# Layer 1's stick-breaking tails as one-pass products of split values, and unit 5 as a split unit

### What is the reference?

```python
def stick_breaking(q, k, v, bias, q_pos, k_pos):
    z = (jnp.einsum('bqhd,bkhd->bhqk', q, k).astype(F32) * (SB_HEAD_DIM ** -0.5)
         + bias.astype(F32)[None, :, None, None])
    valid = k_pos[None, :] < q_pos[:, None]
    log_beta = jax.nn.log_sigmoid(z)
    log_rest = jnp.where(valid, log_beta - z, 0.0)
    tail = lax.cumsum(log_rest, axis=3, reverse=True) - log_rest
    w = jnp.where(valid, jnp.exp(log_beta + tail), 0.0)
    return jnp.einsum('bhqk,bkhd->bqhd', w, v.astype(F32))
...
    h = x @ p['w_in']
    u_a, q_b, k_b, v_b, q_c, k_c, v_c, g_c = jnp.split(h, list(np.cumsum(SPLITS)[:-1]), axis=-1)
```

### Which lines change?

In layer 1 the softplus values are cut into a high half (ScalarE, over the retention state's buffer `SR`) and a low half (VectorE, over the other part of `ZT`), and the tails become one-pass products, by block of 128 columns over all four heads in three banks, with the samples in a fourth. They move from behind unit 9 to behind unit 11; `SR` is loaded after them, and its scaling moves from unit 9 to unit 14. Unit 5 of layer 1 becomes a split unit. In split units of the input matrix the products come in three runs of eight (high by high, high by low, low by high) in place of tile by tile, and the wait for the low weights stands before the third run only. The retention's inner products and key transposes move from unit 13 to 15. In layer 1 ScalarE's evacuation of the first S5 half and the third correction move ahead of the last three tiles of x. In layer 0 the turn of the S5 matrix moves from behind unit 4 into unit 5, and the value transposes come ahead of the first S5 readout.

```diff
 SPLIT = [i for i in range(N_IN, UNITS) if not UP <= i < UP + RAW_UP]
-EARLY = [list(range(8, 20)), list(range(6, 20))]
+EARLY = [list(range(8, 20)), list(range(5, 20))]
 SPLITS = [EARLY[L] + SPLIT for L in range(DEPTH)]
...
 EARLY_MOVED = [(9, 10, 14, 16), (4, 5, 11, 13)]
-EARLY_AT = ["ABCDABCDAEFA", "ABCDABCDABDEFA"]
+EARLY_AT = ["ABCDABCDAEFA", "DABCDABCDABDEFA"]
 SRING = 4
...
        "out": 17, "rt": 17, "yt": 17, "gmean": 18, "rms": 18, "gvar": 18},
-      {"b0": 2, "b1": 3, "ss": 4, "tab": 4, "sc": 5, "c0": 6, "logs": 6, "vbt": 8, "srg": 9,
-       "c1": 10, "tails": 9, "glu": 13, "inner": 13, "kt": 13, "values": 14, "sv": 15, "rsq": 15, "vt": 16,
+      {"b0": 2, "b1": 3, "ss": 4, "tab": 4, "sc": 5, "c0": 6, "logs": 6, "vbt": 8, "srg": 14,
+       "c1": 10, "tails": 11, "glu": 13, "inner": 15, "kt": 15, "values": 14, "sv": 15, "rsq": 15, "vt": 16,
        "rt": 16, "yt": 16, "out": 17, "vb": 16, "gmean": 18, "rms": 18, "gvar": 18}]
...
         Z, SPL = ZT[:, 0], ZT[:, 1]
+        spl_lo = at("spl_lo", [P, 1600], over=("ZT", 1600), dt=F32R)
         here[0] += 4 * (SRING * 8 * P - 3200)
...
+        spl_hi = at("spl_hi", [P, 1600], over=("SR", 0), dt=F32R)
         zgs = [at("zg0", [P, KT, GB], over=("SR", 0)), at("zg1", [P, KT, GB], over=("hb", 2 * T))]
...
         rms2 = at("rms2", [P, 2, T], over=("sqt", 0))
+        tails_r = at("tails_r", [P, 2, P], over=("sqt", 2 * T), dt=F32R)
         ysb = at("ysb", [P, 2, 256], over=("sqt", 0))
...
                         pages(L, "kpool", i - 4, 4)
-                    if i == 8:
+                    if L == 0 and i == 8:
                         sp.dma_start(SR[:], A["sret"][L]).then_inc(S("ld_sr"), 16)
...
                         pages(L, "vpool", i - 13, 4)
+                    if L > 0 and i == 16:
+                        need(sp, "sbs", L, 4)
+                        sp.dma_start(SR[:], A["sret"][L]).then_inc(S("ld_sr"), 16)
                     if i == UP + N_UP // 2 and L + 1 < DEPTH:
...
-            def tile8(L, i, out, rhs, ready=None):
+            def tile8(L, i, out, rhs, ready=None, between=None):
...
                         ready(k)
+                    if between and k == 2:
+                        between(L)
                     ins = mm(out, ring[:, ring_slot(n), k], rhs(k), start=(k == 0), stop=(k == 7))
...
                 n, wh = L * UNITS + i, we_hi[early_home(L, i)]
-                wait_low(pe, L, i)
+                pe.wait_ge(S("w_hi"), split_count(L, i))
+                if i == EARLY[L][0]:
+                    pe.wait_ge(S("x_hi"), L * (KT + 2) + 2)
+                for k in range(8):
+                    mm(out, wh[:, k], xe_hi[:, k], start=(k == 0), stop=False)
                 for k in range(8):
...
                         pe.wait_ge(S("x_lo"), L * (KT + 2) + 1 + k // (KT // 2))
-                    wl = ring_lo[:, ring_slot(n), k]
-                    mm(out, wh[:, k], xe_hi[:, k], start=(k == 0), stop=False)
                     mm(out, wh[:, k], xe_lo[:, k], start=False, stop=False)
-                    ins = mm(out, wl, xe_hi[:, k], start=False, stop=(k == 7))
+                wait_low(pe, L, i)
+                for k in range(8):
+                    ins = mm(out, ring_lo[:, ring_slot(n), k], xe_hi[:, k], start=False, stop=(k == 7))
                 E.did(ins, "used")
...
+                if L == 0:
+                    pe.wait_ge(S("ld_cst"), 16)
                 need(pe, "cf", L, 1)
...
+            def sb_tails_split(L):
+                need(pe, "spl", L, 2)
+                banks = [claim(4 + b, "zsub", L, b + 1) for b in range(3)]
+                outs = [b.rearrange("p (h c) -> p h c", h=HEADS) for b in banks]
+                parts = [s[:, 0:HEADS * DEC].rearrange("p (h c) -> p h c", c=DEC) for s in (spl_hi, spl_lo)]
+                tri, ones = tails_r[:, 0], tails_r[:, 1]
+                for b in range(3):
+                    for s in parts:
+                        ins = mm(outs[b], tri, s[:, :, b * P:(b + 1) * P], start=(s is parts[0]),
+                                 stop=(b != 1 and s is parts[1]))
+                    if b == 1:
+                        for s in parts:
+                            ins = mm(outs[b], ones, s[:, :, SEQ:DEC], start=False, stop=(s is parts[1]))
+                    E.did(ins, "sbs")
+                bank = claim(3, "zsub", L, 4)
+                for s in (spl_hi, spl_lo):
+                    s0, s1 = s[:, 4 * DEC:4 * DEC + 32], s[:, 4 * DEC + 32:4 * DEC + 64]
+                    mm(bank[:, 0:64], tri, s[:, 4 * DEC:4 * DEC + 64], start=(s is spl_hi), stop=False)
+                    ins = mm(bank[:, 0:32], ones, s1, start=False, stop=(s is spl_lo))
+                E.did(ins, "sbs")
             def sb_tails(L):
...
                         tile8(L, i, out, lambda k: x[:, k],
-                              (lambda k: need(pe, "x", L, k + 1)) if i == RAW else None)
-                    if L == 0 and i == at_["tb"]:
-                        pe.wait_ge(S("ld_cst"), 16)
-                        s5_turn_b(L)
+                              (lambda k: need(pe, "x", L, k + 1)) if i == RAW else None,
+                              s5_turn_b if L == 0 and i == at_["tb"] + 1 else None)
                     if i == at_["b0"]:
...
                         s5_b(L, 1)
+                    if L == 0 and i == at_["vbt"]:
+                        vb_transposes(L)
                     if i == at_["c0"]:
                         s5_c(L, 0)
-                    if i == at_["vbt"]:
+                    if L > 0 and i == at_["vbt"]:
                         vb_transposes(L)
...
                     if i == at_["tails"]:
-                        sb_tails(L)
+                        sb_tails_split(L) if L > 0 else sb_tails(L)
                     if i == at_["glu"]:
...
                         correction(1)
+                    if L > 0 and t == 4:
+                        correction(2)
+                        s5_evac(L, 0)
                     if L == 0 and t == 2:
                         s5_turns_up(0, 0)
-                if AT[L]["b0"] < RAW:
-                    s5_evac(L, 0)
-                correction(2)
                 if L == 0:
+                    correction(2)
                     neg_c(0)
...
                         upper_early(L)
+                        if L > 0:
+                            split_hi_early(L, 5)
                     if i + EARLY_BY in EARLY[L] and i not in EARLY_MOVED[L]:
                         split_hi_early(L, i + EARLY_BY)
-                    if i == at_["c1"]:
+                    if L > 0 and i == 9:
+                        E.did(nc.scalar.copy(tails_r[:], cst[:, CONSTS.index("tri"):CONSTS.index("ones") + 1]))
+                        need(act, "spl", L, 1)
+                        E.did(nc.scalar.copy(spl_hi[:], SPL[:]), "spe")
+                    if i == (at_["c1"], 12)[L]:
                         need(act, "zmin", L, 1)
...
+            def sb_low(L):
+                need(dve, "spe", L, 2)
+                E.did(tt(spl_lo[:], SPL[:], spl_hi[:].bitcast(F32), ALU.subtract), "spl")
+            def sb_third_parts(L):
+                Z3 = Z[:, 0:HEADS * DEC].rearrange("p (h c) -> p h c", c=DEC)
+                for b in range(3):
+                    need(dve, "sbs", L, b + 1)
+                    part = Z3[:, :, b * P:(b + 1) * P]
+                    E.did(tt(part, part, ps[:, 4 + b].rearrange("p (h c) -> p h c", h=HEADS), ALU.subtract), "zsub")
+                need(dve, "sbs", L, 4)
+                E.did(tt(Z[:, 4 * DEC:4 * DEC + 64], Z[:, 4 * DEC:4 * DEC + 64], ps[:, 3, 0:64], ALU.subtract), "zsub")
+                E.settle()
+                E.did(ts(Z[:], Z[:], 0.0, None, ALU.min), "zmin")
             def sb_third(L):
...
                     lower_early(L, 1)
+                    split_lo_early(L, 5)
                     split_lo_early(L, 6)
...
                     split_lo_early(L, 11)
+                    sb_low(L)
                     split_lo_early(L, 12)
-                    sb_third(L)
                     s5_skip(L, 1)
+                    sb_third_parts(L)
                     split_lo_early(L, 13)
...
                     split_lo_early(L, 15)
+                    sb_out(L)
+                    split_lo_early(L, 16)
                 ret_inner(L)
...
                 else:
-                    split_lo_early(L, 16)
-                    sb_out(L)
                     conv_prev(L)
```

### What does the profiler show before the change?

The page is one execution under the profiler, slowest core; times in us unless marked ns, Lnnn a source line. Parts: engine busy times, 40 slices in busy tenths (PEclk is TensorE's granted clock), DMA queues, the critical chain, the costliest instruction groups (busy, mean ns, idle before and its releaser), DMA issues.

```text
span 655.6 us, 14247 instructions
## 1 busy us (share of the span) xinstructions
PE 647.7 (99%) x5418; PEld 617.9 (94%) x5418; DVE 547.2 (83%) x1160; ACT 431.2 (66%) x737; POOL 122.2 (19%) x160
## 2 busy tenths in 40 slices
PE   8999999999999999999999999999999999999997
PEld 6789989999999999999987998999999999999996
DVE  7899989889998988789578896898999898874653
ACT  6878578777666666645848853976867666653343
POOL 0060020230222221200227020104022222220011
PEclk9999999999999999999999999999999999999999
DMA  8776534665674556553457572475666465556401
GB/s 320 240 284 223 190 103 153 240 156 196 210 254 154 201 184 193 194 191 130 162 176 242 188 221 105 133 255 145 224 200 212 145 212 180 184 195 199 163 37 66
DMA packets 43206, 122.33 MB, mean 187 GB/s; under 512 B 5570, under 2 KB 15202, under 8 KB 42626
## 3 DMA queue, kind: packets, MB, share of 16 engines
q1 hardware_dynamic: 40754, 115.68, 51.8%
q0 software_dynamic: 1088, 4.11, 2.7%
q10 hardware_dynamic: 1296, 1.63, 0.7%
HBM read 115.79 MB, written 5.61 MB: 185 GB/s over the span
## 4 chain that ended last, share of the span: by engine, by line
PE 92%; DVE 3%; SPq 1%; DMA 1%; ACT 1%; issue 1%; DVEq 0%; ACTq 0%
PE ps L491 19%; PE ps L492 19%; PE ps L493 19%; PE ps L567 5%; PE ps L515 4%; PE ps L516 4%; PE ps L517 4%; PE ps L484 2%; PE ps L501 2%; PE ps L500 2%; PE ps L504 2%; DMA ring<-in_units 1%; PE ps L1012 1%; PE ps L1008 1%; PE ps L1007 1%
## 5 line engine op out<-in xcount | busy, mean ns | idle before, releaser
L1731 DVE TENSOR_TENSOR w_lo<-ring,w_hi 128x1024 fp32r<-128x1024 f32 x144 | 176.4, 1227 | 28.9 <-ACT w_hi L1080 27.4
L1080 ACT CAST w_hi<-ring 128x1024 fp32r<-128x1024 f32 x144 | 150.0, 1043 | 56.4 <-PE ps L493 53.5
L491 PE MATMUL ps<-x_hi,w_hi 128*128 128x264 f32 x608 | 172.5, 284 | 0.0
L492 PE MATMUL ps<-x_lo,w_hi 128*128 128x264 f32 x608 | 172.2, 283 | 0.0
L493 PE MATMUL ps<-x_hi,w_lo 128*128 128x264 f32 x608 | 172.1, 283 | 0.0
L492 PEld LDWEIGHTS ps<-x_lo,w_hi 128*128 128x128 f32 x608 | 114.6, 188 | 0.0
L491 PEld LDWEIGHTS ps<-x_hi,w_hi 128*128 128x128 f32 x608 | 114.5, 188 | 0.0
L493 PEld LDWEIGHTS ps<-x_hi,w_lo 128*128 128x128 f32 x608 | 114.0, 187 | 0.0
L491 PE MATMUL ps<-hff_hi,w_hi 128*128 128x264 f32 x352 | 100.2, 285 | 0.0
L493 PE MATMUL ps<-hff_hi,w_lo 128*128 128x264 f32 x352 | 99.9, 284 | 0.0
L492 PE MATMUL ps<-hff_lo,w_hi 128*128 128x264 f32 x352 | 99.7, 283 | 0.0
(11 more groups left out here) (424 smaller groups left out, 1370.7 us busy)
## 6 DMA issues: line engine op xcount, KB each, us to landing
ring<-in_units SPq DMA_DIRECT2D x187, 512.0 KB, 3.7
kv<-in_kpool SPq DMA_DIRECT2D x32, 128.0 KB, 2.3
kv<-in_vpool SPq DMA_DIRECT2D x32, 128.0 KB, 2.5
SR<-in_sret SPq DMA_DIRECT2D x2, 1024.0 KB, 6.0
out_rsample<-SR POOLq DMA_DIRECT2D x2, 1024.0 KB, 5.8
out_kv<-hb ACTq DMA_DIRECT2D x2, 528.0 KB, 4.7
VBC<-v_rows POOLq DMA_DIRECT2D x8, 128.0 KB, 3.2
out_y<-x SPq DMA_DIRECT2D x3, 264.0 KB, 2.1
```

Source lines behind the costliest of these rows:

```text
L491: mm(out, wh, hi, start=start, stop=False)
L492: mm(out, wh, lo, start=False, stop=False)
L1080: E.did(nc.scalar.copy(w_hi[:, split_slot(i)], ring[:, ring_slot(n)]), "w_hi")
L1731: E.did(tt(w_lo[:, slot], ring[:, ring_slot(L * UNITS + i)], w_hi[:, slot].bitcast(F32), ALU.subtract), "w_lo")
```

### How long did it take before?

| | before |
|---|---|
| time, median of 3 | 657.22 us (657.08 to 657.38) |
| profiled execution | 657.35 us, span 655.6 us |
| TensorE busy, share of span | 647.7 us, 99% |
| VectorE busy | 547.2 us, 83% |
| ScalarE busy | 431.2 us, 66% |
| chain that ended last, TensorE's share | 92% |
| layer 1, 359.6 to 400.0 us: VectorE busy | 37.7 of 40.4 us (11.59 + 4.17 + 21.92 in three windows) |
| granted TensorE clock | 0.998 of full speed |

### Did it help?

Change in run time: +0.44%.

The changed kernel takes 659.51 us (median of 6 runs, 659.1 to 661.76) against 657.15 us before (656.66 to 657.59): ratio 1.0044, 95% interval 1.0034 to 1.0055. It is slower, and lies just above the range. The profiled execution took 661.76 us, the longest of the six.

A forecast was written before the change was run, and what follows sets the result against it. The prediction took TensorE to bound layer 1's input stage. Layer 1 losing about 1.0 us and layer 0 gaining about 0.7 us gave +0.3 us, 657.5 us, range 654.6 to 659.3.

The forecast's parts named there:

- The step that failed: Layer 1's second S5 readout: TensorE waits until about 379.6 us; 1.1 us gained against 2.1 us of tails, 1.0 us lost.
- The two terms of the sum: Layer 1: TensorE's second S5 readout comes 1.1 us earlier; the new tails, still to do, take an estimated 2.1 us.
- the sum for layer 1: Layer 1 around the second S5 readout: 1.1 us gained against 2.1 us to do, a loss of about 1.0 us.
- Unit 5: Layer 1's input stage: splitting unit 5 takes TensorE from 3.83 to 2.92 us, 0.9 us less, not expected to be seen.
- The slower way that the prediction named: VectorE's added low halves, estimated 3 us, delay unit 13, rotary step and retention: 1.5 us more, 659.0 us; slower 0.26.
- Layer 0: Transposes fill TensorE's 0.63 us wait for the first S5 half, the moved step matrix a little more: about 0.7 us gained.

### Why was the prediction wrong?

It forecast 657.5 us, 0.3 us over the kernel before and within the noise; measured are 659.5 us, and 660.0 us in a second session against 656.8 us before. That TensorE would come early to the second S5 readout and wait there was foreseen; what that wait does to the work behind it was not.

- *The main cause.* The tails, 4.1 us of TensorE's work, stood just before the second S5 readout of layer 1, and VectorE needed that time to finish the second S5 half. The change takes them from there. VectorE's half comes only 0.5 us earlier (379.36 against 379.86 us), so TensorE idles for 2.66 us, its clock drops to 1.2 GHz and stays low through most or all of the readout and half or more of the next unit, and the tails, 2.2 us in their faster form, still have to be done. With the old tails put back in their place, and VectorE's subtraction behind them with them, but the rest of the change kept, the kernel took 656.9 us, 3.1 us less and the same as before the change. So moving the tails costs all that the kernel lost; their new form in the old place was not run by itself.
- *The step that failed.* The prediction said that TensorE would wait until about 379.6 us and then set 1.1 us gained against 2.1 us of tails still to do: layer 1 loses 1.0 us. From its first product to the up projection layer 1 lost 4.9 us in one profile (125.2 against 120.4 us before) and 3.6 us in another (124.0 us). The two terms of the sum held nearly: counted from the start of layer 1 the readout came 0.9 us earlier, and the tails took 2.2 us. What the sum lacked is what a wait does to the work after it: it left the readout and the next unit as they were at full clock, 4.1 us, and they took 6.9 us in the first profile and 5.7 us in the other. With 22 products that nobody reads put into the wait the clock stayed full, the two took 4.1 us, and the kernel 658.1 us: the fall of the clock costs 1.9 us of the 3.2 us over the kernel before.
- *A wait that it did not see.* The retention's inner products and key transposes moved two units later, right ahead of the samples' products, which then wait 0.61 us for VectorE to have read the keys. The kernel before has no such wait, and the sum for layer 1 has no term for it. The 0.61 us stand in the five profiles of kernels with this move; the move was not undone by itself.
- *Unit 5.* The prediction took 0.9 us for splitting it, the full-precision unit counted to its last end (3.83 us) and the split one from start to start (2.92 us). From start to start the first takes 3.67 us, and unit 5 split takes 3.02 and 3.04 us, so the saving is 0.65 us. That next to nothing of it would arrive was right. Where it goes was not: it was to vanish in the wait at the readout, but most of it is gone at the scores right behind unit 5, where ScalarE's table work, itself 0.44 us later for the copy of unit 5's high half, keeps the chain from moving up. With unit 5 in full precision again TensorE reached the readout only 0.2 us later, and the kernel took 660.7 us, no less.
- *VectorE's added work.* The slower way that the prediction named, VectorE passing the delay of its added halves on to unit 13 and the retention, did not come: VectorE waits 3.20 us for the tails. It holds TensorE 0.40 us in unit 14, when the old tails are put back. The 0.6 us in unit 10 are no such delay, as the low half is ready there 0.5 us sooner than before (375.4 against 375.9 us) and TensorE comes earlier still, ahead of a readout that has to wait anyhow.
- *Layer 0.* It was to give 0.7 us. Layer 1 begins at 329.95 us in the one profile of the kernel before. In the five profiles of kernels with the changed layer 0 it begins at 329.74 us once and at 328.46 to 329.02 us in the others, so the gain is 0.2 us once and 0.9 to 1.5 us otherwise. Where it is 0.2 us, the high weights of unit 8 waited 3.32 us for their load (1.85 us before, 1.5 to 2.0 us in the others), and the wait for the first S5 half was 0.77 us (0.63 us before, 0.20 to 0.30 us in the others). So 0.7 us was rather too little, and this gain hid a part of what layer 1 lost. No run settled it by itself.

The fall itself is stated by the Trainium skill, "TensorE: Matmul & The Clock Gate", section "HAM oscillation — how this bites in real kernels": a wait between stretches of matmuls lets the clock drop, and the next stretch starts cold. This case's trace agrees, with a granted clock of 0.50 from 380 to 384 us behind the 2.66 us of waiting; in the page's case the waits are for DMA, here the wait is for VectorE.

### What carries over to other kernels?

Work on the bounding engine may be covering another engine's latency: before making it shorter or moving it, look at what the next instruction behind it waits for and when that is ready. Here that date moved by 0.5 us while the work before it shrank by nearly 5 us, 4.1 us of tails and 0.65 us of unit 5. A wait of TensorE has a second price in the work after it, so read the granted clock in narrow windows there, and try filling the hole with products that nobody reads: that shows how much of a loss is clock and how much is order, here 1.9 and 1.3 us.

### What did the runs show of the hardware?

The length of the slow stretch differs between executions of one kernel behind the same wait. As an estimate from the granted clocks, with a window's low time counted as its length times (1 - clock) / 0.5, the windows from 378 us on give 1.1 + 2.0 + 2.0 + 1.7 = 6.8 us in one profile (0.72, 0.50, 0.50, 0.57) and 1.1 + 2.0 + 0.3 = 3.4 us in the other (0.73, 0.50, 0.92), after 2.66 and 2.67 us of idling. That goes with a spread of 2.7 us among the first six runs of the changed kernel; with 22 unread products in the wait, ten runs lay within 0.8 us.
